# One Strassen level in the first feed-forward block of a two-block transformer kernel (Trainium2, one core)

## The diff under test

The u, v and down products of the first feed-forward block are made by one Strassen level. A pair of feature tiles of u, and one of v, is a "matrix" (22 of them); each takes seven units of 4 x 3 matmuls of 128x128 by 128x512 instead of eight such units. The order is: P1 and P2 of the first eight matrices, then the other five units of each of these, then seven units each of the other fourteen. VectorE forms the sums of the right-hand side (h by quarters) once, the sums of weight blocks, and the seven sums of results for each matrix. The first convolution tap moves to ScalarE, the other two stay on VectorE, as does the multiplication by v; VectorE also forms four sums of gate blocks for each pair, and ScalarE sends them to HBM. The down products read them back, ten pairs in two groups of 3 and 7, each of seven kinds of unit; the eleventh pair is multiplied plainly at the end, as before. Low parts of weight blocks: GpSimd makes those of the first 16 units (P1 and P2 of the first eight matrices), VectorE all the others. x is kept in HBM and brought back. The places in SBUF are laid out anew (class `Places`). The second feed-forward block keeps its sizes, its order and its split between GpSimd and VectorE (its new argument, `7 * PAIRS`, is the number of its up units).

The core of the diff:

```diff
--- before.py
+++ after.py
@@ -1336,24 +1336,26 @@
 P1, P2, P7, P6, P5, P3, P4 = range(7)
+SIZES_1, SIZES_2 = (3, 7), (4, 5, 6)
+DOWN_1 = (P1, P2, P7, P6, P4, P5, P3)
+DOWN_2 = (P1, P2, P7, P6, P5, P3, P4)
...
-    def __init__(self, n_up):
-        self.n_up = n_up
+    def __init__(self, n_up, sizes, down_order, pool_until):
+        self.n_up, self.sizes, self.down_order, self.pool_until = n_up, sizes, down_order, pool_until
...
-        return n < self.first_down and self.all[n][1] in RAW_KIND
+        return n < self.pool_until and self.all[n][1] in RAW_KIND
...
+    MATS = 2 * PAIRS
+    units = Units(MATS, SIZES_1, DOWN_1, 2 * EARLY)
+    UP, ALL = units.first_down, len(units.all)
...
...
+                def weights_low(n):
+                    hi, lo = w_parts(n)
+                    pool.wait_ge(w_hi_s, n + 1)
+                    nc.gpsimd.tensor_tensor(lo[:, :], source(n), f32(hi[:, :]), ALU.subtract).then_inc(pool_lo, 1)
...
+                for n in range(2, UP):
+                    if units.on_pool(n):
+                        weights_low(n)
...
-                def products(n, f, hi=None, lo=None):
-                    pe.wait_ge(lo_s[n], f + 1)
-                    pe.wait_ge(taken[n], f)
-                    for a in range(2):
-                        for k in range(KT):
-                            mm = up_step(n, a, k, hi or w_hi[n], lo or w_lo[n])
-                    mm.then_inc(done[n], 1)
...
+                def up_unit(n):
+                    w, i = units.all[n]
+                    hi, lo = w_parts(n)
+                    bank_free(w, i)
+                    low_done(pe, n)
+                    for kk in range(HALF):
+                        if w == 0:
+                            pe.wait_ge(t_lo_s, HALF * (P7, P6, P5, P3, P4).index(i) + kk + 1)
+                        mm = three_products(nc, UP_BANK[i], hi[:, col4[kk]], lo[:, col4[kk]], b_hi[i][:, kk, :],
+                                            b_lo[i][:, kk, :], kk == 0, kk == HALF - 1)
+                    mm.then_inc(done, 1)
+
...
+                def down_unit(n):
+                    w, i = units.all[n]
+                    b, s = n - UP, units.step(n)
+                    (q, j), g = units.place[w], b % 4
+                    hi, lo = w_parts(n)
+                    if j == 0:
+                        set_free(s)
+                    low_done(pe, n)
+                    pe.wait_ge(gate_lo_s, b + 1)
+                    for t in range(HALF):
+                        mm = three_products(nc, sets[s % 2][:, t, :], hi[:, col4[t]], lo[:, col4[t]], gate_hi[g][:, :],
+                                            gate_lo[g][:, :], j == 0, j == SIZES_1[q] - 1)
+                    mm.then_inc(done, 1)
 
...
+                for n in range(2, 2 * EARLY):
+                    early_product(n, 0, HALF)
+                for n in range(2 * EARLY, UP):
+                    up_unit(n)
+                for n in range(UP, ALL):
+                    down_unit(n)
...
+                def copy_p1(w):
+                    x = w // 2
+                    act.wait_ge(done, units.at[(w, P1)] + 1)
+                    if w % 2:
+                        act.wait_ge(u2_s, w)
+                        act.wait_ge(c11_s, w)
+                    else:
+                        act.wait_ge(spilled[x % 2], spills(x - 2))
+                    nc.scalar.copy(p1_at(w), A_BANK).then_inc(p_s, 1)
...
+                def conv_start(x, row):
+                    f = 2 * x + row
+                    if row == 0:
+                        act.wait_ge(c11_s, 2 * x + 1)
+                        act.wait_ge(c12_s, 2 * x + 1)
+                    else:
+                        act.wait_ge(v_s, 2 * x + 1)
+                        act.wait_ge(c21_s, 2 * x + 1)
+                    nc.scalar.activation(blk(x, 2 * row, 2), ublk(x, 2 * row, 2), ACT.Identity,
+                                         bias=c.col("conv_b", f), scale=c.col("conv_w", 3 * f + 2)).then_inc(conv_first, 1)
+
+                def gelu_row(x, row):
+                    act.wait_ge(conv_s, 4 * x + 2 * row + 2)
+                    nc.scalar.activation(blk(x, 2 * row, 2), blk(x, 2 * row, 2), ACT.Gelu).then_inc(gelu_s, 1)
...
+                def gate_high(b):
+                    act.wait_ge(gin_s[b % 4], 16 * (b // 4 + 1))
+                    act.wait_ge(done, UP + b - 3)
+                    nc.scalar.copy(gate_hi[b % 4][:, :], gate_raw[b % 4][:, :]).then_inc(gate_hi_s, 1)
+
+                def start_sum(i):
+                    act.wait_ge(done, units.down_at(0, i, SIZES_1[0] - 1) + 1)
+                    nc.scalar.copy(total[i][:, :, :], sets[DOWN_1.index(i) % 2]).then_inc(act_sum, 1)
+
...
-                def convolve(f):
-                    dve.wait_ge(taken["u"], f + 1)
-                    if not isinstance(f, int) or f:
-                        dve.wait_ge(g_lo_s, f)
-                    w = lambda k: c.vec[:, bass.ds(f * 3 + (VEC["conv_w"][0] + k), 1)]
-                    bias = c.vec[:, bass.ds(f + VEC["conv_b"][0], 1)]
-                    nc.vector.tensor_scalar(conv, u, w(2), bias, ALU.mult, ALU.add).then_inc(conv_s, 1)
-                    dve.wait_ge(conv_s, f * 3 + 1)
-                    nc.vector.scalar_tensor_tensor(conv[:, 1:T], u[:, 0:T - 1], w(1), conv[:, 1:T], ALU.mult, ALU.add)\
-                        .then_inc(conv_s, 1)
-                    dve.wait_ge(conv_s, f * 3 + 2)
-                    nc.vector.scalar_tensor_tensor(conv[:, 2:T], u[:, 0:T - 2], w(0), conv[:, 2:T], ALU.mult, ALU.add)\
-                        .then_inc(conv_s, 1)
-
-                def multiply(f):
-                    dve.wait_ge(gelu_s, f + 1)
-                    dve.wait_ge(done["v"], f + 1)
-                    nc.vector.tensor_tensor(halves(conv), halves(conv), up["v"][:, :, :], ALU.mult)\
...
+                def weights_sum(n):
+                    w, i = units.all[n]
+                    t = raws[buffer_of(w)]
+                    a11, a12, a21, a22 = t[:, 0, 0:512], t[:, 0, 512:1024], t[:, 1, 0:512], t[:, 1, 512:1024]
+                    if i == P7:
+                        for f in range(2):
+                            dve.wait_ge(raw_loaded(w, f), 16 * loads_before(w, f))
+                        op = nc.vector.tensor_tensor(a21, a11, a21, ALU.subtract)
+                    elif i == P6:
+                        dve.wait_ge(wsum_s, units.combined[units.at[(w, P7)]])
+                        op = nc.vector.tensor_tensor(a21, a22, a21, ALU.subtract)
+                    elif i == P5:
+                        dve.wait_ge(wsum_s, units.combined[units.at[(w, P6)]])
+                        if EARLY <= w < MATS:
+                            low_done(dve, units.at[(w, P1)])
+                        op = nc.vector.tensor_tensor(a11, a21, a11, ALU.add)
+                    else:
+                        if EARLY <= w < MATS:
+                            low_done(dve, units.at[(w, P2)])
+                        op = nc.vector.tensor_tensor(a12, a12, a21, ALU.subtract)
+                    op.then_inc(wsum_s, 1)
+
+                def weights_low(n):
+                    hi, lo = w_parts(n)
+                    dve.wait_ge(w_hi_s, n + 1)
+                    nc.vector.tensor_tensor(lo[:, :], source(n), f32(hi[:, :]), ALU.subtract).then_inc(dve_lo, 1)
+
+                def out11(w):
+                    x = w // 2
+                    to = blk(x, 4) if w % 2 else ublk(x, 0)
+                    if w < EARLY:
+                        dve.wait_ge(p2_back[w % 4], 16 * (w // 4 + 1))
+                        nc.vector.tensor_tensor(to, p1_at(w), to, ALU.add).then_inc(c11_s, 1)
+                    else:
+                        dve.wait_ge(done, units.at[(w, P2)] + 1)
+                        dve.wait_ge(p_s, EARLY + w + 1)
+                        nc.vector.tensor_tensor(to, B_BANK, p1_at(w), ALU.add).then_inc(c11_s, 1)
+
+                def out_u2(w):
+                    x = w // 2
+                    dve.wait_ge(done, units.at[(w, P6)] + 1)
+                    if w % 2:
+                        dve.wait_ge(c21_s, w)
+                    elif x < 2:
+                        dve.wait_ge(t_hi_s, 5 * HALF)
+                    elif w < EARLY:
+                        dve.wait_ge(spilled[x % 2], spills(x - 2))
+                    nc.vector.tensor_tensor(u2_at(w), F_BANK, p1_at(w), ALU.add).then_inc(u2_s, 1)
+
+                def out22(w):
+                    x = w // 2
+                    dve.wait_ge(done, units.at[(w, P5)] + 1)
+                    dve.wait_ge(u2_s, w + 1)
+                    nc.vector.tensor_tensor(y_at(w), C_BANK, u2_at(w), ALU.add).then_inc(y_s, 1)
+                    dve.wait_ge(y_s, w + 1)
+                    if w % 2:
+                        dve.wait_ge(g_s, 4 * x + 1)
+                    to = blk(x, 4) if w % 2 else ublk(x, 3)
+                    nc.vector.tensor_tensor(to, E_BANK, y_at(w), ALU.add)
```

(231 more changed lines are left out.)

1089 lines of the change are left out of this document (715 added, 374 removed).

## The computation

```python
def conv_ffn(h, w_in, conv_w, conv_b, w_out):          # h: 1024 x 1024, D_FF = 2816
    u, v = jnp.split(h @ w_in, 2, axis=-1)             # two products 1024 x 1024 x 2816
    u = causal_depthwise_conv(u, conv_w) + conv_b      # 3 taps over the tokens
    return (jax.nn.gelu(u, approximate=False) * v) @ w_out   # 1024 x 2816 x 1024

# in the first block
    x = x + gt_m * y                                   # y: attention output @ w_o
    h = rmsnorm(x, g_ffn[i]) * (1 + sc_f) + sh_f
    x = x + gt_f * conv_ffn(h, ...)
# then the second block: rmsnorm, w_in, RG-LRU and window attention, w_out, and
    f = jnp.square(jax.nn.relu(u @ w_ff1)) @ w_ff2     # second feed-forward block, width 4096
```

## Baseline

| what | value |
|---|---|
| time, median of 3 runs | 2457.25 us (2455.79 to 2460.84) |
| the profiled execution: time, span in the trace | 2458.0 us, 2456.1 us |
| TensorE busy | 2300.6 us (94%), 11293 matmuls |
| VectorE busy | 1549.3 us (63%) |
| ScalarE busy | 1017.3 us (41%) |
| GpSimd busy | 487.9 us (20%) |
| DMA | 220.37 MB, mean 90 GB/s |
| mean granted TensorE clock, share of full speed | 0.949 |

### One profiled run, no edit

How to read it: one execution, slowest core, us unless ns; L and a number is a source line. 1 busy time by engine, 2 the same in 40 slices (tenths; PEclk the granted TensorE clock), 3 DMA queues, 4 the chain that set the end, 5 groups by cost and what they waited for, 6 DMA issues and landing times. The chain is left out here.

```text
span 2456.1 us, 30997 instructions
## 1 busy us (share of the span) xinstructions
PE 2300.6 (94%) x11293; PEld 1947.3 (79%) x11293; DVE 1549.3 (63%) x2482; ACT 1017.3 (41%) x1692; POOL 487.9 (20%) x418
## 2 busy tenths in 40 slices
PE   8989699989999999999999998978989999999996
PEld 5779688877888888888888888957878788788875
DVE  7699666656544334344433857465489977757797
ACT  5478555444321211212121546176554333554441
POOL 2021122114232212122221211111430122000002
PEclk9975599999999999999999999989999999999997
DMA  9024100005211111111111010001255544854431
GB/s 371 18 78 154 56 20 10 26 1 172 86 52 52 40 46 50 44 51 51 51 34 52 26 35 26 18 18 52 80 189 183 206 150 157 309 163 144 152 95 69
DMA packets 71329, 220.37 MB, mean 90 GB/s; under 512 B 8720, under 2 KB 12976, under 8 KB 68784
## 3 DMA queue, kind: packets, MB, share of 16 engines
q1 hardware_dynamic: 66752, 190.32, 22.8%
q10 hardware_dynamic: 4464, 28.58, 2.8%
HBM read 178.24 MB, written 40.63 MB: 89 GB/s over the span
## 5 line engine op out<-in xcount | busy, mean ns | idle before, releaser
L1979 ACT CAST w_hi<-w_raw 128x512 fp32r<-128x512 f32 x152 | 94.1, 622 | 230.1 <-PE set L160 99.2
L158 PE MATMUL set<-gate_hi,w_hi 128*128 128x512 f32 x420 | 164.6, 392 | 3.3 <-issue 2.6
L3454 DVE TENSOR_SCALAR work<-work,vec 128x1024 f32<-128x1024 f32 x22 | 17.9, 813 | 236.0 <-ACT work L3184 228.9
L160 PE MATMUL set<-gate_hi,w_lo 128*128 128x512 f32 x420 | 164.3, 391 | 0.0
L159 PE MATMUL set<-gate_lo,w_hi 128*128 128x512 f32 x420 | 164.3, 391 | 0.0
L3476 DVE SCALAR_TENSOR_TENSOR x<-down,mod,x 128x512 f32<-128x512 f32 x160 | 120.0, 750 | 66.4 <-PE down L160 64.4
L158 PE MATMUL set<-b_hi,w_hi 128*128 128x512 f32 x384 | 151.1, 393 | 5.8 <-DVE w_lo L2309 5.8
L159 PE MATMUL set<-b_lo,w_hi 128*128 128x512 f32 x384 | 150.6, 392 | 0.0
L160 PE MATMUL set<-b_hi,w_lo 128*128 128x512 f32 x384 | 150.6, 392 | 0.0
L158 PE MATMUL v_ps<-z_hi,ffn_v_hi 128*128 128x512 f32 x336 | 133.0, 396 | 0.0
L158 PE MATMUL u_ps<-z_hi,ffn_u_hi 128*128 128x512 f32 x336 | 133.0, 396 | 0.0
(11 more groups left out here) (568 smaller groups left out, 6519.8 us busy)
## 6 DMA issues: line engine op xcount, KB each, us to landing
w_raw<-in_w_ff SPq DMA_DIRECT2D x53, 512.0 KB, 3.8
gate_raw<-gates SPq DMA_DIRECT2D x105, 256.0 KB, 2.8
gates<-x ACTq DMA_DIRECT2D x15, 1536.0 KB, 5.7
ada<-in_ada_w SPq DMA_DIRECT2D x32, 512.0 KB, 3.3
work<-in_f_w_u SPq DMA_DIRECT2D x22, 512.0 KB, 3.4
work<-in_f_w_v SPq DMA_DIRECT2D x22, 512.0 KB, 3.6
work<-in_f_w_out SPq DMA_DIRECT2D x22, 512.0 KB, 4.3
down_raw<-in_w_ff SPq DMA_DIRECT2D x18, 512.0 KB, 5.0
```

The costliest lines, as they stand in the source:

```text
L158: nc.tensor.matmul(out, w_hi, x_hi, start=start, stop=False)
L160: return nc.tensor.matmul(out, w_lo, x_hi, start=False, stop=stop)
L1979: nc.scalar.copy(w_parts(n)[0][:, :], source(n)).then_inc(w_hi_s, 1)
L3454: nc.vector.tensor_scalar(conv, u, w(2), bias, ALU.mult, ALU.add).then_inc(conv_s, 1)
```

## Timing with the edit

New time over old: 0.9675, so faster.

The changed kernel takes 2378.84 us, median of 4 runs (2375.7 to 2379.24), against 2457.96 us for the kernel before (median of 4 runs): ratio 0.9675, 95% interval 0.9663 to 0.9687. That is 79 us faster; 54 us was forecast, with 2385 us as the lower end of the range. The profiled execution took 2375.7 us and has a span of 2373.9 us, 82.2 us less than that of before.

What follows compares the result with a forecast made beforehand. TensorE was taken to bound the first feed-forward block; 88 us of matmuls removed less 34 us given back made 54 us saved, 2403 us, with 2385 to 2430 us in 8 of 10 cases.

Steps and rivals of the forecast that it cites:

- 88 us of matmuls: First feed-forward block: 1848 up matmuls for 2112 and 936 down for 1056, 384 fewer, worth 88 us.
- 34 us given back: Up and down products: work moved onto VectorE, bunched sums, start and entry into the mixer take back 34 us.
- one pace for both kernels: First feed-forward block: matmuls follow each other at 670/2913 = 0.230 us, the distance used to price those removed.
- what VectorE gives back: First four pairs: VectorE bounds, 32.7 us against TensorE's 27.6 us; about 5 us lost per pair, some 18 us in all.
- the price of an instruction: VectorE work in the pairs: 0.69 us per 128x512 low part or sum, 1.28 us per convolution tap.
- the later pairs fit: Later u and v pairs: VectorE needs 35.5 us against 38.6 us of TensorE, so it nearly fits.
- folds and totals: Second down group, P2 and P4: folds of 0.75 us and totals of 2.29 us bunch, about 8 us lost.
- The rest: Splits of h at the start, a late last fold and the entry into the mixer: another 8 us lost.
- The forecast way to end slower: VectorE can't sustain over 90% in late pairs, clock falls; 40, 30 and 20 us more, 2465 us; slower 0.03.

## Review

### Why the kernel got faster by more than forecast

The change makes the u, v and down products of the first feed-forward block by one Strassen level. It was forecast to save 54 us (88 us of matmuls, less 34 us given back) with 2385 us as the lower end of the range; it saved 79 us, to 2378.84 us. The path was right, two terms of the sum were not: the pace of the matmuls that stay was taken as the same in both kernels, which left out 12.8 us, and 34 us were to be given back where the trace has 22.1 us.

**Main cause: 384 matmuls fewer in a block that TensorE bounds.** The forecast said that one Strassen level takes 264 up and 120 down matmuls off the path that sets the end, worth 88 us at 0.230 us each. That held. At the paces of the kernel before (0.232 us for u and v, 0.227 us for down) they are 61.3 + 27.3 = 88.6 us. And they really sit on the path: with one unit in the 14 later matrices multiplied twice, 168 matmuls more, the stretch of the later pairs grew by 38.07 us, 0.2266 us for each.

**Failed step: one pace for both kernels.** The forecast used one distance from matmul to matmul, 0.230 us, an average over the stages of the kernel before, for both kernels. But the kernel before ran u, v and the attention output at 0.232 us, from an operand of 8 rows of 1044 columns; the changed kernel splits h into blocks of 512 columns in buffers of their own and runs all at 0.2267 us. Over 1848 up matmuls that is 10.2 us and over 384 of the attention output 2.1 us, 12.3 us in all; with 0.5 us in the down products it is 12.8 us. That the place of the operands sets the pace: with the changed kernel's moving operands 16 bytes further on and the order of the products as it was, the distance rose to 0.2334 us and the kernel took 2391.7 us, 13 us more. And the attention output has the same order, count and shapes in both kernels and went from 5.57 to 5.44 us per 24 matmuls. For the u and v products of the kernel before the proof isn't complete, as their order changed too and no change of place brought them to 0.227 us: rows of 1056 columns gave 0.230 us, and the same 64 bytes further on 0.232 us, both with a time of the kernel that can't be told from before. Which places are quick stays open.

**Failed step: what VectorE gives back.** The forecast was 18 us in the first four pairs (its own 5.1 us a pair would be 20.4 us), where only ten units of TensorE time (27.2 us) stand against 44 VectorE instructions. VectorE did bound there, but the four pairs took 117.49 us against 4 x 27.2 = 108.8 us: 8.7 us lost. The mechanism was right and the price of an instruction wrong. It was taken as its duration, 0.69 us and 1.28 us; back to back they start 0.60 us and 1.20 us apart, so that a pair needs 40 x 0.602 + 4 x 1.195 = 28.9 us and not 32.7 us. That is 6.8 us in four pairs; about 1.8 us more is the clock, granted at 0.94 in the third pair. The price is shown by a run: with 8 VectorE instructions more in each of six later pairs the kernel stayed at 2379.0 us, where a reckoning by durations had 2395 us. That VectorE bounds the first four pairs is read from its busy time, 113.78 us, and from TensorE's waits; no run gave VectorE less to do there and left GpSimd alone. With 8 low parts of these pairs made by GpSimd instead, they took 116.7 us, as other VectorE instructions became longer.

**Right: the later pairs fit.** VectorE was reckoned at 35.5 us of TensorE's 38.6 us; the pairs ran without a wait, 38.08 us each, except 0.1 us in the first. By the distances VectorE needs 31.3 us of them.

**Near sum by luck, wrong place: the down products.** The forecast was 8 us lost to folds and totals that bunch in the second group of down units. That group lost 0.9 us (134.16 us for 49 units of 2.72 us is 133.3 us). The first group lost 6.8 us (63.91 us for 21 units, 57.1 us), and not to VectorE. The waits in that stretch of the changed kernel, from 1088 to 1126 us (who waited for whom: us in total, times, longest):

```profile
ACT f_gate_hi L3503 <- DMA f_gate_raw<-gates: 17.0, 8, 5.2
DVE f_gate_lo L4029 <- ACT f_gate_hi L3503: 16.2, 9, 6.2
PE banks L158 <- issue: 3.7, 3, 2.5
```

Gate values come late from HBM, so their split and then TensorE wait; the first wait is the longest. These are rows around it (start, duration, in brackets the wait before):

```profile
1083.48 0.33 SPq L2952 DMA_DIRECT2D f_gate_raw<-gates  x1
1085.48 0.69 DVE L4029 TENSOR_TENSOR f_gate_lo<-f_gate_raw,f_gate_hi 128x512 fp32r<-128x512 f32 x1 [0.22 <-ACT f_gate_hi L3503]
1093.81 1.75 SPq L2962 DMA_DIRECT2D x<-x_keep  x4
1095.60 0.43 SPq L2952 DMA_DIRECT2D f_gate_raw<-gates  x1
1101.09 0.62 ACT L3503 CAST f_gate_hi<-f_gate_raw 128x512 fp32r<-128x512 f32 x1 [5.19 <-DMA f_gate_raw<-gates]
1103.13 0.47 PE L158 MATMUL banks<-f_gate_hi,f_w_hi 128*128 128x512 f32 x1 [2.54 <-issue]
```

The load of gate values at 1095.60 us was issued late. Its buffer was free at about 1086.2 us, with the end of the VectorE row; but in the program's order on SyncE's queue it stands behind a quarter of x, and that waits until the last gate values are written, 10.0 us:

```profile
SPq L2962 <- DMA gates<-x: 10.0, 1, 10.0
```

After TensorE's wait the granted clock was 0.76 for 5 us (part of them at 1.2 GHz instead of 2.4 GHz), which belongs to the 6.8 us:

```profile
1105.00:1110.00 5.00, 5.00 (x18) 3.98 (x17) 3.68 (x6) 1.63 (x3) 0.00 (x0) 0.76 1.03 406
```

The loads behind it were slow as well. There the first group's gates and weights, three quarters of x and weights for the second group all move at once. From 1060 to 1130 us the transfers of the gate values took 6.4 us from issue to landing in the median, against 2.8 us over the whole kernel:

```profile
f_gate_raw<-gates SPq DMA_DIRECT2D x21, 256.0 KB, 6.4
```

and this is the stretch from 1100 to 1120 us (length, PE, PEld, DVE, ACT, POOL, clock, DMA share, GB/s):

```profile
1100.00:1120.00 20.00, 16.40 (x63) 12.34 (x61) 12.70 (x20) 7.74 (x12) 0.00 (x0) 0.91 1.03 400
```

These are 400 GB/s with the queues full. The Trainium skill, Perfetto Trace Analysis, section "Roofline", gives about 435 GB/s for the 16 DMA engines together, and the trace agrees with a limit near it. No run moved the load ahead of the quarter of x or put these transfers at other times, so the cause is read from the waits, and how the loss divides between the late issue and the full queues stays open.

**The rest.** 8 us were forecast for the start, the last fold and the entry into the mixer. The start (the first 16 units) lost 2.1 us. The attention output lost 5.7 us (3.6 us longer in spite of a pace 2.1 us better): 3.7 us is one wait of TensorE for the squares of the meta tokens, which ScalarE makes at 577.9 us and made at 570.8 us before, and the rest is about what the lower clock there costs (0.95 for 0.97). The last pair lost 5.4 us, about as much as before, and the mixer nothing.

**The sum.** Fewer matmuls 88.6 us, pace 12.3 us, together 100.9 us. Waits and small work within the block: 655.0 - 2784 x 0.2267 = 23.9 us after, and 737.8 - 2112 x 0.2322 - 1056 x 0.2272 = 7.5 us before, so 16.4 us given back, and 5.7 us ahead of it: 22.1 us, where 34 us were forecast. That leaves 78.8 us; with 0.5 us of pace in the down products and the 3.0 us elsewhere it is the 82 us between the two profiled executions, of which the second lies 3 us below the median of its kernel. The 3.0 us elsewhere are within what the runs of one kernel differ by (2455.79 to 2460.84 us before) and have no cause shown.

The forecast way to end slower, that VectorE can't be kept over 90% busy beside TensorE, is ruled out for these pairs: with the extra instructions it was busy 96% of 190 us, and TensorE waited for nothing. (The terms given for it add up to 2467 us, not 2465 us.)

### What to carry to other kernels

Price an engine that is to run full by the distance between the starts of neighbouring instructions in a stretch where it never waits, not by their durations: here 0.60 us for 0.685 us, 12% of the reckoning. Before you move operands to other buffers, look at the matmul distance of each stage by itself, for an average over stages hides two paces, and a new layout was worth 2% of the time of the matmuls here, and 16 bytes cost 3%. Where values go through HBM between two stages, reckon the transfers of the first microseconds after the turn by themselves, and look at what each load stands behind in its queue: a mean of 116 GB/s hid 20 us at 400 GB/s, and one load was issued 9 us after its buffer was free.

### What the runs showed of the hardware that was not expected

- The distance of 128x128 by 128x512 matmuls at full clock depends on where the operands lie in SBUF: 0.2267 us in the changed kernel, 0.2334 us with its moving operands 16 bytes further on; 0.232 us in the kernel before with rows of 4176 bytes, 0.230 us with rows of 4224 bytes, 0.232 us with these 64 bytes further on. The rule is open.
- VectorE instructions of 128x512 in float32 last 0.685 us and start 0.602 us apart; of 128x1023, 1.28 us and 1.195 us. The first holds with SBUF and with PSUM inputs; the second was seen with SBUF inputs only.
- VectorE was busy 96% of 190 us next to a TensorE that never waited.
- After a wait of 1.93 us (with the extra VectorE instructions) and after one of 2.54 us (changed kernel) TensorE's granted clock was 0.76 in a stretch of 5 us that held no wait.
